# Smaller row capacities for some ranks of experts, and a new sequence of expert blocks

### Which function is being tuned?

```python
logits = (xt @ w_router + b_router).astype(jnp.float32)
top_val, top_idx = lax.top_k(logits, TOP_K_EXPERTS)
gates = jax.nn.softmax(top_val, axis=-1)
...
def expert_block(args):
    e, tok = args
    xb = xt[tok]
    gu = xb @ w_gu[e] + b_gu[e]              # 1024 -> 2048
    gate = jnp.minimum(gu[:, 0::2], SWIGLU_LIMIT)
    up = jnp.clip(gu[:, 1::2], -SWIGLU_LIMIT, SWIGLU_LIMIT)
    h = (up + 1.0) * (gate * jax.nn.sigmoid(gate * SWIGLU_ALPHA))
    return h @ w_dn[e] + b_dn[e]             # 1024 -> 1024
...
y = jnp.zeros((T, D), jnp.float32).at[row_tok].add(out * row_gate)
```

### What does the change do?

Ranks 1 and 2 had 128+64 rows and get 128+32; ranks 6 to 9 had 128 and get 64+32; the others keep theirs (rank 0: 128+64, ranks 3 to 5: 128, 10 to 21: 64, 22 to 30: 32, 31: 128). The sequence goes from 35 blocks to 39: those of 128 rows from 11 to 7, those of 64 from 15 to 17, those of 32 from 9 to 15. The order of the ranks is a new one throughout. The rows in DRAM that a rank may use stay where they are; the list of rows that are filled with zeros, in an earlier stage, is worked out from the capacities. VectorE works out an expert's capacity from its rank by a table of steps instead of by separate comparisons.

```diff
--- before.py
+++ after.py
@@ -44,13 +44,16 @@
 
 
 EARLY = 8
-HEAVY, FULL, LIGHT, EARLIEST = 3, 10, 22, N_EXP - 1
+HEAVY, FULL, EARLIEST = 3, 10, N_EXP - 1
 HALF_C = C // 2
-ORDER = (31, 21, 11, 19, 2, 2, 10, 23, 14, 25, 1, 1, 12, 27, 3, 20, 7, 17, 5, 22, 9, 30, 6, 29, 8, 28, 4, 26, 15, 18, 0, 0, 16, 24, 13)
+CAP_STEPS = ((1, -32), (3, -32), (6, -32), (10, -32), (22, -32), (EARLIEST, 96))
+CAP = [192 + sum(w for at, w in CAP_STEPS if r >= at) for r in range(N_EXP)]
+PARTS = {192: (4, 2), 160: (4, 1), 128: (4,), 96: (2, 1), 64: (2,), 32: (1,)}
+ORDER = (31, 26, 10, 28, 5, 20, 3, 23, 6, 6, 13, 27, 0, 0, 12, 25, 8, 8, 11, 19, 4, 14, 7, 7, 15, 29, 1, 1, 21, 24, 9, 9, 18, 22, 2, 2, 16, 30, 17)
 SEQUENCE = []
 for _r in ORDER:
     _part = sum(r == _r for r, _, _ in SEQUENCE)
-    SEQUENCE.append((_r, 1 if LIGHT <= _r < EARLIEST else 2 if _part or FULL <= _r < EARLIEST else 4, _part))
+    SEQUENCE.append((_r, PARTS[CAP[_r]][_part], _part))
 ROW_OF_RANK = [C * (r + min(r, FULL) + 2 * min(r, HEAVY) + (r == EARLIEST)) for r in range(N_EXP)]
 FIRST_UNIT = ROW_OF_RANK[EARLIEST] // P
 EXTRA_ROW = ROW_OF_RANK[EARLIEST] + P
@@ -59,7 +62,7 @@
 
 def _most_extra():
     left, n = S * TOP_E, 0
-    caps = sorted(64 + 64 * (r < FULL) + 64 * (r < HEAVY) + 64 * (r == EARLIEST) - 32 * (LIGHT <= r < EARLIEST) for r in range(N_EXP))
+    caps = sorted(CAP)
     for cost in sorted([c + 1 for c in caps] + [P] * N_EXP * STEPS):
         if cost <= left:
             left, n = left - cost, n + 1
@@ -69,9 +72,9 @@
 EXTRA = _most_extra()
 UNITS = EXTRA_ROW // P + EXTRA
 BLOCKS = N_EXP + EXTRA
-UNWRITTEN = [ROW_OF_RANK[r] + 3 * C for r in range(HEAVY)] + [ROW_OF_RANK[EARLIEST] - C] + \
-            list(range(EXTRA_ROW, EXTRA_ROW + EXTRA * P, C))
-UNWRITTEN_HALVES = [ROW_OF_RANK[r] + HALF_C for r in range(LIGHT, EARLIEST)]
+ROWS_WRITTEN = {ROW_OF_RANK[r] + n for r in range(N_EXP) for n in range(CAP[r])}
+UNWRITTEN_HALVES = [at for at in range(0, (UNITS - EXTRA) * P, HALF_C) if at not in ROWS_WRITTEN]
+UNWRITTEN = list(range(EXTRA_ROW, EXTRA_ROW + EXTRA * P, C))
 NEG = -1e30
 TAKEN = -3e38
 DECAY = float(np.exp(-0.5))
@@ -120,6 +123,8 @@
              ("expert", np.broadcast_to(np.arange(N_EXP)[None, :], (P, N_EXP))),
              ("picks", p % N_EXP == np.arange(N_EXP)[None, :]),
              ("tie", np.broadcast_to(np.where(np.arange(N_EXP) == 0, -1e6, -np.arange(N_EXP))[None, :], (P, N_EXP))),
+             ("cap_at", np.broadcast_to(np.array([[at - 0.5 for at, _ in CAP_STEPS]]), (P, len(CAP_STEPS)))),
+             ("cap_by", np.broadcast_to(np.array([[w for _, w in CAP_STEPS]]), (P, len(CAP_STEPS)))),
              ("fold", p % 32 == np.arange(32)[None, :]),
              ("steps", np.broadcast_to(P * np.arange(STEPS)[None, :] + 0.5, (P, STEPS))),
              ("eps", np.broadcast_to(np.array([[1e-6, 1e-5, GN_EPS]]), (P, 3)))]
@@ -1605,7 +1610,7 @@
         yb_ready, ys_ready, yb_stored, ys_stored = sem("yb_ready"), sem("ys_ready"), sem("yb_stored"), sem("ys_stored")
         fence_zero, fenced = sem("fence_zero"), sem("fenced")
         NR = NT * TOP_E
-        row = e(nc.sbuf_tensor("expert_rows", [P, 14, N_EXP], F32))
+        row = e(nc.sbuf_tensor("expert_rows", [P, 11, N_EXP], F32))
         triple = e(nc.sbuf_tensor("blocks_of_expert", [P, 3, N_EXP], F32))
         turned_rows = e(nc.sbuf_tensor("rows_times_picks", [P, 3, N_EXP], F32))
         own_rows = e(nc.sbuf_tensor("rows_by_expert", [P, 3], F32))
@@ -1616,6 +1621,7 @@
         Rh = sg_s[:, 0:8 * UNITS].rearrange("p (j n) -> p j n", n=UNITS)
         product = hT_s[:, :].rearrange("p (j n) -> p j n", n=N_EXP * NT)
         passed = y_s[:, 0:N_EXP * STEPS].rearrange("p (j n) -> p j n", n=STEPS)
+        stepped = y_s[:, 0:N_EXP * len(CAP_STEPS)].rearrange("p (j n) -> p j n", n=len(CAP_STEPS))
         past = y_s[:, 0:NT * N_EXP].rearrange("p (j n) -> p j n", n=N_EXP)
         picks_ready, at_done, expert_ready, rt_step = sem("picks_ready"), sem("expert_at_done"), sem("expert_at_ready"), sem("place_step")
         hot_ready, ids_done, ids_ready = sem("slot_hot_ready"), sem("ids_done"), sem("ids_ready")
@@ -1644,7 +1650,8 @@
             return last_user[SEQUENCE[n][0]] == n
 
         def row_of(n):
-            return ROW_OF_RANK[SEQUENCE[n][0]] + P * SEQUENCE[n][2]
+            r, _, part = SEQUENCE[n]
+            return ROW_OF_RANK[r] + 32 * PARTS[CAP[r]][0] * part
 
         def extra_count(eng):
             eng.wait_ge(expert_ready, 2)
@@ -2122,23 +2129,21 @@
             count = [0]
             total, pos, picked = sh.total[:, :], sh.pos[:, :, :], sh.hot[:, :, :, :].rearrange("p k a b -> p k (a b)")
             _, extra, key, rank, cap, base, delta, over = (row[:, k, :] for k in range(8))
-            is_full, is_heavy, is_first, low_full, low_heavy, is_light = (row[:, k, :] for k in range(8, 14))
+            is_first, low_full, low_heavy = (row[:, k, :] for k in range(8, 11))
             first, upto = triple[:, 1, :], triple[:, 2, :]
             rt(v.scalar_tensor_tensor(key, total, float(N_EXP), sh.const("tie"), ALU.mult, ALU.add))
             rt(v.tensor_tensor(beats, along(key, N_EXP, 1), along(key, N_EXP, 2), ALU.is_gt))
             rt(v.tensor_reduce(rank, beats, AX.X, ALU.add))
             v.tensor_copy(triple[:, 0, :], rank)
-            v.tensor_scalar(is_full, rank, FULL - 0.5, float(C), ALU.is_lt, ALU.mult)
-            v.tensor_scalar(is_heavy, rank, HEAVY - 0.5, float(C), ALU.is_lt, ALU.mult)
             v.tensor_scalar(is_first, rank, EARLIEST - 0.5, float(C), ALU.is_gt, ALU.mult)
-            v.tensor_scalar(is_light, rank, LIGHT - 0.5, -float(HALF_C), ALU.is_gt, ALU.mult)
             v.tensor_scalar(low_full, rank, float(FULL), None, ALU.min)
-            rt(v.tensor_scalar(low_heavy, rank, float(HEAVY), 2.0, ALU.min, ALU.mult))
-            v.tensor_tensor(cap, is_full, is_heavy, ALU.add)
-            rt(v.tensor_tensor(base, low_full, low_heavy, ALU.add))
-            rt(v.tensor_tensor(base, base, rank, ALU.add))
-            rt(v.scalar_tensor_tensor(cap, cap, float(C), is_light, ALU.add, ALU.add))
-            rt(v.scalar_tensor_tensor(cap, is_first, 1.5, cap, ALU.mult, ALU.add))
+            v.tensor_scalar(low_heavy, rank, float(HEAVY), 2.0, ALU.min, ALU.mult)
+            rt(v.tensor_tensor(stepped, along(rank, len(CAP_STEPS), 2), along(sh.const("cap_at"), N_EXP, 1), ALU.is_gt))
+            v.tensor_tensor(base, low_full, low_heavy, ALU.add)
+            rt(v.tensor_tensor(stepped, stepped, along(sh.const("cap_by"), N_EXP, 1), ALU.mult))
+            v.tensor_tensor(base, base, rank, ALU.add)
+            rt(v.tensor_reduce(cap, stepped, AX.X, ALU.add))
+            rt(v.tensor_scalar(cap, cap, 192.0, None, ALU.add))
             v.tensor_tensor(over, total, cap, ALU.subtract)
             rt(v.scalar_tensor_tensor(base, base, float(C), is_first, ALU.mult, ALU.add))
             rt(v.tensor_tensor(passed, along(over, STEPS, 2), along(sh.const("steps"), N_EXP, 1), ALU.is_gt))
```

### Where does the old version spend its time?

One profiled execution on the slowest core, in us unless ns is written; L12 is line 12 of the kernel. 1 busy time (PEld: TensorE's weight loads), 2 busy tenths in 40 slices (PEclk: granted clock), 3 DMA queues, 4 the chain that ended last, 5 costly groups with the idle time before them and its releaser, 6 DMA issues. The chain is left out here.

```text
span 1727.2 us, 22879 instructions
## 1 busy us (share of the span) xinstructions
PE 1538.7 (89%) x9376; PEld 761.9 (44%) x9376; DVE 538.6 (31%) x1105; ACT 255.7 (15%) x510; POOL 130.2 (8%) x116
## 2 busy tenths in 40 slices
PE   5998897677888979999979999999999998899974
PEld 1784274277774544343313333444443433334321
DVE  0223995854445755212100211121011011102104
ACT  1322555322221110000000000000000000000000
POOL 1350000011110001000000000000000000000003
PEclk9999998688778969999989999999999999999997
DMA  8422300589005268998999899999999999998997
GB/s 344 176 69 86 146 1 7 200 208 207 17 3 192 110 214 323 403 368 318 408 416 394 346 406 416 426 417 419 425 417 420 420 414 414 415 414 344 360 386 274
DMA packets 95695, 507.03 MB, mean 294 GB/s; under 512 B 13111, under 2 KB 24292, under 8 KB 43940
## 3 DMA queue, kind: packets, MB, share of 16 engines
q1 hardware_dynamic: 78118, 469.34, 69.2%
q0 software_dynamic: 5520, 19.27, 3.1%
q10 hardware_dynamic: 11952, 16.95, 2.8%
HBM read 472.22 MB, written 33.29 MB: 293 GB/s over the span
## 5 line engine op out<-in xcount | busy, mean ns | idle before, releaser
L1785 PE MATMUL ps_big<-w_gu_raw,xT_big 128*128 128x512 f32 x704 | 310.8, 599 | 1.9 <-ACT xT_big L2005 1.2
L1785 PEld LDWEIGHTS ps_big<-w_gu_raw,xT_big 128*128 128x128 f32 x704 | 132.4, 191 | 165.2 <-issue 160.1
L1808 PE MATMUL ps_y<-w_out_sb,hT_big 128*128 128x512 f32 x352 | 156.3, 597 | 2.1 <-DMA w_out_sb<-w_dn_dram 2.1
L1790 PE MATMUL ps_small<-w_gu_raw,xT_small 128*64 128x512 f32 x512 | 115.6, 597 | 5.1 <-DMA w_gu_raw<-w_gu_dram 5.1
L1790 PE MATMUL ps_big<-w_gu_raw,xT_big 128*64 128x512 f32 x448 | 101.9, 598 | 8.1 <-DMA w_gu_raw<-w_gu_dram 7.8
L2058 DVE COPY hT_small<-ps_small 128x256 f32<-128x256 f32 (+1 forms) x17 | 9.4, 550 | 295.6 <-PE ps_small L1780 295.6
L1808 PEld LDWEIGHTS ps_y<-w_out_sb,hT_big 128*128 128x128 f32 x352 | 65.1, 190 | 80.3 <-issue 76.2
L1977 ACT ACTIVATE cat_tm<-cat_tm 128x1024 f32<-128x1024 f32 (+1 forms) x18 | 16.0, 891 | 560.0 <-DVE cat_tm L2066 560.0
L1796 PE MATMUL ps_small<-w_gu_raw,xT_small 128*32 128x512 f32 x576 | 70.9, 621 | 11.8 <-DMA w_gu_raw<-w_gu_dram 11.8
L2081 DVE TENSOR_SCALAR cat_tm<-ps_small 128x256 f32<-128x256 f32 (+1 forms) x17 | 9.4, 551 | 221.7 <-PE ps_small L1790 125.1
L1790 PEld LDWEIGHTS ps_small<-w_gu_raw,xT_small 128*64 128x64 f32 x512 | 34.5, 136 | 76.0 <-issue 60.5
(11 more groups left out here) (431 smaller groups left out, 2044.6 us busy)
## 6 DMA issues: line engine op xcount, KB each, us to landing
w_gu_raw<-w_gu_dram SPq DMA_DIRECT2D x256, 1024.0 KB, 19.3
w_out_sb<-w_dn_dram SPq DMA_DIRECT2D x128, 1024.0 KB, 20.7
w_out_sb<-w_ada_dram SPq DMA_DIRECT2D x16, 1024.0 KB, 7.7
y_dram<-zero_rows SPq DMA_DIRECT2D x60, 256.0 KB, 4.9
w_out_sb<-w_ada_dram SPq DMA_DIRECT2D x16, 512.0 KB, 10.8
y_dram<-modb ACTq DMA_DIRECT2D x11, 512.0 KB, 7.7
w_in_sb<-w_in_dram ACTq DMA_DIRECT2D x5, 1024.0 KB, 5.1
w_out_sb<-w_out_dram SPq DMA_DIRECT2D x1, 4096.0 KB, 12.7
```

The source lines that it names most:

```text
L1785: last = pe.matmul(ps[:, q, :], xT[:, n, :], wg[n][:, q * 512:(q + 1) * 512], start=False, stop=(n == NG - 1))
L1790: last = pe.matmul(ps[HB * (q % 2):HB * (q % 2) + HB, q // 2, :], xT[:, n, 0:HB], wg[n][:, q * 512:(q + 1) * 512], start=False, stop=(n == ...
L1808: last = pe.matmul(ps_y[:, q, :], hT[:, (2 * n + k) * P:(2 * n + k + 1) * P], wd[:, n, k, q * 512:(q + 1) * 512], start=False, stop=(n == ...
```

### How fast was the old version?

| | before |
|---|---|
| median of 3 runs | 1723.98 us |
| profiled execution, its own time | 1729.02 us |
| profiled execution, span | 1727.2 us |
| TensorE (PE) busy | 1538.7 us (89%) |
| VectorE (DVE) busy | 538.6 us (31%) |
| ScalarE (ACT) busy | 255.7 us (15%) |
| moved by DMA | 507.03 MB, mean 294 GB/s |

### What was expected?

The prediction took the expert stage to be bound by the stream of weights. 20 us of pauses won and 4 us from 192 fewer rows summed to -24 us: 1700 us, range 1687 to 1714.

### Faster or slower?

Change in run time: -0.51%.

The changed kernel takes 1716.72 us (median of 17 runs, 1714.7 to 1721.49), beside 1725.78 us for the kernel before (17 runs); the ratio is 0.9949, with a 95% interval of 0.9934 to 0.9964. By the ratio that is 8.8 us less, where 24 were forecast. The profiled execution took 1720.07 us, its span was 1718.3 us.

What follows compares the result with a forecast made beforehand.

Steps and rivals of the forecast that it cites:

- The weight stream sets the end, and TensorE's saved work does not: Expert stage, about 690 to 1689 us: bound by the stream of weights, so TensorE's saved work is not on the path.
- the 55 us of TensorE work that were to be saved: Expert stage: four 128-row blocks out, two of 64 and six of 32 in, saving TensorE 55 us less four blocks' fixed cost.
- The pauses come from a heavy start and from the experts in two parts of 128 and 64 rows, and 20 of 32 us go away: Expert stage: the weight stream stops where TensorE returns buffers late, losing 32 us, of which 20 us are won.
- the four stretches counted before the change: Expert stage: stretches at 316, 352, 355 and 369 GB/s, losing 9.9, 8.1, 7.7 and 6.1 us against 420.
- 192 rows fewer give 4 us: Gathers and stores of the expert stage: 192 rows fewer, 1.6 MB, or 4 us at 420 GB/s.
- The stream stays at 420 GB/s where it is full: Weight stream of the expert stage: full transfers move 420 GB/s, the rate used to count pauses and saved rows.
- An extra block at the end, the rival: End of expert stage: an expert overflows its smaller capacity, 30 us weights plus some ten TensorE, about 1740 us; slower 0.09.
- A fall of the granted clock: TensorE after idle stretches: the clock may fall, making some blocks late and taking a few us back.

### Why was the prediction wrong?

The direction was right and the size was not: 24 us less were forecast, within 10 to 37, and 8.8 came (ratio 0.9949, 0.9934 to 0.9964). **The main cause of the measured gain is that the stream of weights pauses less: 41.0 us of pauses became 24.6. The main cause of the shortfall is that the weight packets themselves became slower, by 9.2 us in sum, of which 7 come from a shift of the weight tiles by 64 bytes in SBUF.** Of the 15 us that are missing, 9 are these packets, some 4 are pauses that stayed, and 1.5 the rows. Point by point:

- **The weight stream sets the end, and TensorE's saved work does not: right.** The whole changed kernel took 33 us off TensorE's busy time (1538.7 to 1505.8) and 8.8 off the time. With a second block of 64 rows in place of 32 at ranks 6 to 9, TensorE had 34 us more to do, the pauses stayed (26.4 after 27.4 us), and the kernel was 7 to 10 us slower, with 7.7 us more of DMA packets. Of the 55 us of TensorE work that were to be saved, less the fixed cost of four blocks, 33 came.
- **The pauses come from a heavy start and from the experts in two parts of 128 and 64 rows, and 20 of 32 us go away: right in kind, 4 us too many.** The packets show 16.4 us of pauses gone. In the kernel before, an expert in two parts of 128 and 64 rows paused the stream twice, at ranks 2, 1 and 0, for 32.9 us in all; the other 7 to 8 us lie mostly at the start and the end of the stage, in both kernels. With ranks 1 and 2 alone at 128+32, in the old sequence, the second pause of each was gone, 8.7 us together, and the kernel was 12 us faster (0.993, 0.9906 to 0.9954). The first pause of rank 2, 8.9 us before and 10.5 there, shrank to 3.6 us only in the new sequence, and the two pauses of rank 0 went from 10.8 to 8.7 us with its capacity unchanged. Ahead of both ranks the old sequence has an expert of 64 rows and the new one an expert of 32; no run changed that alone. The four experts at 64+32 show no pause. Rank 0 kept 8.7 us, where 8 were forecast; ranks 1 and 2 kept 8.4 us, where 4 were forecast for all six other split experts. That the four stretches counted before the change came to 32 us is partly luck: a fifth, 800 to 850 us at 366 GB/s with the second pause of rank 2, was passed over, and the one put down to a heavy start, 760 to 800 us, holds that expert's first pause.
- **192 rows fewer give 4 us: right in kind, smaller in size.** Gathers and stores took 2.5 us less of the engines' time.
- **The stream stays at 420 GB/s where it is full: wrong, and this is the step that failed.** The sum took the bytes and the pauses, and a full stream as a fixed rate. The diff's 12 columns of constants for the capacity table, with one column more for blocks and one for units, moved every tile behind them: the down weights from a multiple of 256 bytes to 64 past it, the gate weights from 160 to 224. The share of the 8 KB weight packets at 309 ns, the shortest but for a few dozen packets, fell from 0.66 to 0.24. The kernel before with nothing but this shift showed 0.25, had 7.0 us more of weight packets and was 0.43% slower (interval 0.21 to 0.64%). The changed kernel with the old places restored took 1708.68 us, 0.9888 of the kernel before (0.9853 to 0.9922): a gain of 19 us, inside the forecast range. With both weight tiles at multiples of 256 bytes, 93% of the packets took 309 ns and the kernel 1705.25 us.
- **More blocks with narrow gathers, a small cost the prediction did not have.** The changed kernel runs 15 blocks of 32 rows and 17 of 64, where there were 9 and 15. Weight packets of 400 to 560 ns stand beside such gathers and seldom beside those of 128 rows; what they took beyond 309 ns grew from about 10 to about 14 us, and fell to 1.5 us with all gathers at 128 rows. Packets above 560 ns fell by 3 us at the same time, so that with the tiles at the old places all weight packets took only 1.3 us more than in the kernel before.
- **An extra block at the end, the rival: did not occur.** No block of 128 rows ran beyond the seven of the sequence.

A fall of the granted clock was feared too. Its mean went from 0.934 to 0.923. In one place where it fell, TensorE had waited for weights: it was busy for 6.67 of the 10 us from 940 us on, and the clock was 0.50 from 950 to 955 us (1.2 of 2.4 GHz). In the pauses at ranks 0, 1 and 2 the clock is 1.00 and TensorE busy throughout, and it is 1.00 for the last 20 us ahead of each as well, so a slow clock does not explain them. What it cost elsewhere was not measured.

### What carries over to other kernels?

Where a stream of loads sets the time, read three numbers of it separately: its pauses, its bytes, and the duration of one packet. A change of capacities moves the first two by what it computes and the third by where it puts the tiles, so after any edit that adds a column ahead of the weight tiles, compare their addresses, and place them at multiples of 256 bytes. Here both tiles at such multiples saved 12.0 us of packet time beside the changed kernel; the times of the kernels that saved the last 4 of them lie within each other's intervals. To shorten pauses, shorten how long an expert is held whose buffers the next one waits for: a narrower second part did it here, and light experts ahead of the heavy ones go with shorter pauses. Work that TensorE does elsewhere, beside a stream that sets the time, moved the pauses by 1 us when it grew by 34. And a DMA share of 1.01 or a higher GB/s does not say that the wanted bytes move faster; the bytes of their own queue do.

### What did the runs show of the hardware?

The place of the destination within 256 bytes changes an 8 KB packet's duration: 93% at 309 ns with both tiles on a multiple of 256, 66% with the gate tile 160 past one, 24 to 25% with the tiles 64 and 224 past one; the others mostly 311 to 314 or 319 to 321 ns. By tile, a start on a multiple of 256 gave 90 to 94%, one 160 past it 48 to 53%, and one 64 or 224 past it 19 to 31%. Over 47616 packets on 16 engines the shift by 64 bytes alone made 7.0 us. The Trainium skill, "DMA: Bandwidth & Descriptors", section "How a descriptor splits into AXI transactions", says that transfers go in transactions of 256 bytes that begin at 256-byte boundaries, so that an unaligned start costs extra beats of 32 bytes. The direction agrees with these runs. The page tells it of what a transaction reads, and here only the place written to had moved; as an estimate from the page, 64 and 224 leading bytes would be 2 and 7 beats on top of 256, 311 and 317 ns on the measured base of 309. The sizes do not agree: in the changed kernel the packets below 330 ns took 313.0 ns in the mean at 64 past and 313.2 at 224 past, and both tiles have packets at 309, near 313 and near 320. The measurement decides, and what sets the sizes stays open.

Narrow gathers disturb the stream more than wide ones. In the kernel before, 5 us that hold part of a gather of 128 rows move 413 GB/s, and 5 us with a gather of 64 rows move 338; around the others, outside the pauses, it is 415 to 426 and 305 to 364:

```profile
1160.00:1165.00 5.00, 5.00 (x13) 2.04 (x11) 0.00 (x0) 0.00 (x0) 0.00 (x0) 1.00 1.01 413
...
1410.00:1415.00 5.00, 5.00 (x14) 2.22 (x13) 1.23 (x1) 0.00 (x0) 0.00 (x0) 1.00 1.03 338
```

In the changed kernel with its tiles at the old places, the weight packets within 0.5 us of one gather spent 0.01 us beyond 325 ns each at 128 rows, 0.6 at 64 and 0.3 at 32, summed and divided by the 16 engines. The gather's own packets took 1.3, 0.9 and 0.4 us. So a gather of 64 rows cost the stream about 1.5 us in all and one of 128 rows 1.3; for 32 rows it was 0.7. Gathering 2528 rows that nobody reads (10.4 MB) beside the stream gave 1708.5 us in one run, beside a median of 1708.68; it widened the blocks of 32 rows too, and no run widened only those of 64. The Trainium skill, "DMA: Bandwidth & Descriptors", section "The descriptor swizzle", says that in a transfer to 128 partitions each engine writes one port of SBUF. A narrower transfer that sends several engines to the same port would meet the weight packets there; the runs agree with that reading, but the trace names no ports, so the mechanism stays open.
